# First loads in series, weight blocks in halves with own semaphores, and a new place for the third conditioning block, in a two-layer decoder trunk

**Profiler page.** How to read it: one execution, slowest core, us unless ns; L and a number is a source line. 1 busy time by engine, 2 the same in 40 slices (tenths; PEclk the granted TensorE clock), 3 DMA queues, 4 the chain that set the end, 5 groups by cost and what they waited for, 6 DMA issues and landing times.

```text
span 2133.1 us, 35473 instructions; the slowest of 8 cores (2118.4 to 2133.1 us)
## 1 busy us (share of the span) xinstructions
PE 1922.8 (90%) x11354; PEld 918.7 (43%) x11354; DVE 970.4 (45%) x1481; ACT 898.7 (42%) x1456; POOL 363.2 (17%) x324
## 2 busy tenths in 40 slices
PE   1789999789999999977899989989976999999997
PEld 0344555334444444434454444444432344444443
DVE  0345454575344343451334534624526744444446
ACT  0366555443121302452665665655665511111133
POOL 0320000330000000003433423333424300000000
PEclk7699999899999999988999999999988999999999
DMA  9702233424243442400111131131131422222004
GB/s 182 169 16 41 40 64 57 80 40 74 52 73 59 80 79 40 79 3 5 40 29 24 37 65 30 35 63 34 30 72 26 80 40 40 40 40 40 1 1 158
DMA packets 40674, 115.14 MB, mean 54 GB/s; under 512 B 7425, under 2 KB 26114, under 8 KB 36018
## 3 DMA queue, kind: packets, MB, share of 16 engines
q0 software_dynamic: 6080, 75.50, 20.8%
q1 hardware_dynamic: 34418, 37.37, 6.6%
HBM read 161.07 MB, written 8.39 MB: 79 GB/s over the span
## 4 chain that ended last, share of the span: by engine, by line
PE 76%; DVE 5%; issue 5%; DMA 4%; ACT 4%; SPq 2%; another core or an unknown queue 2%; POOL 2%; DVEq 0%; ACTq 0%; POOLq 0%
PE ps L448 21%; PE ps L430 20%; PE ps L688 4%; PE ps L739 4%; PE ps L604 3%; PE ps L754 3%; PE ps L534 3%; PE ps L700 3%; PE ps L716 3%; PE ps L777 3%; PE ps L557 3%; DVE U L1179 2%; PE ps L317 2%; DMA U<-U 2%
## 5 line engine op out<-in xcount | busy, mean ns | idle before, releaser
L430 PE MATMUL ps<-hTs,wsl 128*128 128x512 bf16 x1792 | 393.7, 380 | 9.8 <-DVE U L1200 7.2
L894 ACT ACTIVATE U<-ps 128x512 f32<-128x512 f32 x256 | 152.7, 596 | 482.9 <-PE ps L430 482.0
L448 PE MATMUL ps<-U 128*128 128x512 bf16 x1536 | 344.2, 379 | 0.0
L1212 DVE SCALAR_TENSOR_TENSOR xTs<-ps,modv,xTs 128x512 f32<-128x512 f32 x256 | 192.1, 751 | 234.7 <-PE ps L448 234.7
L1200 DVE SCALAR_TENSOR_TENSOR U<-ps,U 128x512 bf16<-128x512 f32 x256 | 177.0, 691 | 243.5 <-ACT U L894 243.1
L430 PEld LDWEIGHTS ps<-hTs,wsl 128*128 128x128 bf16 x1792 | 175.6, 98 | 224.2 <-issue 16.2
L1074 ACT ACTIVATE U<-ps 128x1024 bf16<-128x1024 f32 x224 | 226.7, 1021 | 58.8 <-PE ps L754 47.6
L448 PEld LDWEIGHTS ps<-U 128*128 128x128 bf16 x1536 | 149.2, 98 | 180.9 <-issue 2.6
L739 PE MATMUL ps<-U 128*128 128x256 bf16 (+1 forms) x1152 | 172.5, 274 | 12.0 <-DVE U L1433 11.5
L688 PE MATMUL ps<-hTs,wsl 128*128 128x512 bf16 x512 | 135.8, 393 | 15.1 <-DVE U L1394 14.9
L1412 DVE SCALAR_TENSOR_TENSOR xTs<-ps,modv,xTs 128x512 f32<-128x512 f32 x128 | 94.4, 749 | 102.7 <-PE ps L777 101.9
(11 more groups left out here) (134 smaller groups left out, 2128.9 us busy)
## 6 DMA issues: line engine op xcount, KB each, us to landing
wsl<-wblk POOLq DMA_DIRECT2D x27, 2048.0 KB, 16.5
U<-wblk POOLq DMA_DIRECT2D x8, 2048.0 KB, 15.9
U<-U SPq DMA_DIRECT2D x256, 64.0 KB, 2.0
xTs<-xT SPq DMA_DIRECT2D x4, 2048.0 KB, 21.6
outT<-xTs SPq DMA_DIRECT2D x32, 256.0 KB, 2.4
U<-U SPq DMA_DIRECT2D x256, 8.0 KB
hTs<-wblk POOLq DMA_DIRECT2D x1, 2048.0 KB, 33.5
U<-pos SPq DMA_DIRECT2D x4, 256.0 KB, 8.7
```

The costliest lines, as they stand in the source:

```text
L430: ins = pe.matmul(B.PS[b], w1[:, k * 1024 + j * 128:k * 1024 + (j + 1) * 128], B.hT[:, k, ts_(tb)], start=(k == 0), stop=(k == 7))
L448: ins = pe.matmul(B.PS[b], w2[:, j * 1024 + dch * 128:j * 1024 + (dch + 1) * 128], B.hid[:, j, ts_(tb)], start=(j == 0), stop=(j == 7))
L894: act.activation(B.msq[j % 2], B.PS[b], AF.Square).then_inc(*T.done("msq", l, g, tb, j))
L1212: dve.scalar_tensor_tensor(B.xT[:, dch, ts_(tb)], B.PS[b], gate[:, dch:dch + 1], B.xT[:, dch, ts_(tb)], ALU.mult, ALU.add).then_inc(*T.don ...
```

**Timings so far.**

| what | value |
|---|---|
| time, median of 3 runs | 2133.78 us |
| lowest run | 2132.3 us |
| profiled execution, its own time | 2134.17 us |
| its span, slowest core (the others 2118.4 to 2132.4) | 2133.1 us |
| TensorE busy, whole span | 1922.8 us (90%) |
| chain that ended last: TensorE's share | 76% |
| 0 to 54 us: TensorE busy, DMA share, granted clock | 8.01 us, 0.96, 0.79 |
| 54 to 80 us | 14.70 us, 0.57, 0.57 |
| 80 to 100 us | 18.46 us, 1.04, 0.78 |
| 100 to 125 us | 18.68 us, 0.32, 0.89 |
| 125 to 160 us | 33.14 us, 0.00, 0.98 |
| 160 to 200 us | 37.92 us, 0.08, 1.00 |

**Reference program.**

```python
D_MODEL, BATCH, SEQ, DEPTH = 1024, 8, 2048, 2          # D_FF = 4096
def reference(x, c, ...):
    c_act = jax.nn.silu(c)
    for i in range(DEPTH):
        mod = c_act @ ada_w[i] + ada_b[i]               # six blocks of 1024 columns
        shift_t, scale_t, gate_t, shift_c, scale_c, gate_c = [m[:, None, :] for m in jnp.split(mod, 6, axis=-1)]
        h = rmsnorm(x, norm_g[i, 0]) * (1.0 + scale_t) + shift_t
        y = gla_mixer(h, ...) if i % 2 == 0 else diff_mixer(h, ...)
        x = x + gate_t * y
        h = rmsnorm(x, norm_g[i, 1]) * (1.0 + scale_c) + shift_c
        x = x + gate_c * (jnp.square(jax.nn.relu(h @ mlp_w1[i])) @ mlp_w2[i])
    return rmsnorm(x, final_g)

def gla_mixer(h, w_in, w_a2, b_a, b_r, norm_g, w_o):    # layer 0
    q, k, v, r, a_lr = jnp.split(h @ w_in, ...)
    log_a = jax.nn.log_sigmoid(a_lr @ w_a2 + b_a) / 16   # decay gate, summed up along each chunk
    ...                                                  # chunked scan over the tokens, four heads
    o = rmsnorm(o, norm_g) * jax.nn.silu(r + b_r)
    return o @ w_o
```

**Modification.** x's first block is now loaded behind the four small loads, and GpSimd waits for it before it issues any weights. The first seven weight blocks are loaded as two halves of 4096 columns, each half with a semaphore of its own (their layout in HBM follows: a conditioning block is split by output columns, glaA into v and q/k, glaB into r and output projection). x's second, third and fourth block follow a glaA half, a glaB half and the other glaB half. The third conditioning block goes half into the free half of the second slot and half into the last quarter of h; its rows move from before the value projections of pass 0 to behind the decays, its columns to the end of that pass. The second half of glaB is issued only behind the first half of these rows. The sums of squares of x's third and fourth block move from the first chunk of a pass to its last, the squares of x's second block are shared between GpSimd and ScalarE, and the shifts follow the decays. The sum of squares of the first block comes ahead of the first conditioning block on TensorE and ScalarE.

```diff
@@ -111,6 +111,10 @@
     (1, 2, 0)[(i - 28) % 3] for i in range(28, NBLK)]
 W_BEFORE = [max((j for j in range(i) if SLOT[j] == SLOT[i]), default=None) for i in range(NBLK)]
 W_COUNT = [SLOT[:i + 1].count(SLOT[i]) for i in range(NBLK)]
+
+
+SPLIT = [BIDX[b] for b in (("ada", 0, 0), ("ada", 0, 1), ("ada", 0, 2), ("glaA", 0), ("glaB", 0), ("glaA", 1), ("glaB", 1))]
+H_COUNT = {i: sum(SLOT[j] == SLOT[i] for j in SPLIT if j <= i) for i in SPLIT}
 
 
 def w_free(i):
@@ -301,16 +305,21 @@
 
 
 def ada_weights(B, l, nb_, k, half):
-    if SLOT[BIDX[("ada", l, nb_)]] == 3:
-        return B.hT[:, k, 1024 + half * 512:1536 + half * 512]
+    if (l, nb_) == (0, 2):
+        return B.hT[:, k, 1536:2048] if half else B.wsl[1][:, 4096 + k * 512:4608 + k * 512]
+    if BIDX[("ada", l, nb_)] in SPLIT:
+        return B.wsl[SLOT[BIDX[("ada", l, nb_)]]][:, half * 4096 + k * 512:half * 4096 + k * 512 + 512]
     return B.wsl[SLOT[BIDX[("ada", l, nb_)]]][:, k * 1024 + half * 512:k * 1024 + half * 512 + 512]
 
 
 def pe_ada_rows(pe, T, B, free, l, nb_):
-    pe.wait_ge(B.wsem[SLOT[BIDX[("ada", l, nb_)]]], B.wval(BIDX[("ada", l, nb_)]))
+    blk = BIDX[("ada", l, nb_)]
+    pe.wait_ge(B.wsem[SLOT[blk]], B.wval(blk))
     pe.wait_ge(*T.need("cact"))
     pe.wait_ge(*T.need("ones"))
     for half in range(2):
+        if half and blk in SPLIT:
+            pe.wait_ge(B.hsem[SLOT[blk]], B.hval(blk))
         b = ada_bank(l, nb_, half)
         claim(pe, T, free, b, "modrow", l, nb_, half)
         for k in range(8):
@@ -466,9 +475,12 @@
     return [B.wsl[SLOT[BIDX[(name, it // 4)]]] for name in ("glaA", "glaB")]
 
 
-def pe_gla_weights(pe, T, B, name, g):
+def pe_gla_weights(pe, T, B, name, g, half):
     i = BIDX[(name, g)]
-    pe.wait_ge(B.wsem[SLOT[i]], B.wval(i))
+    if half:
+        pe.wait_ge(B.hsem[SLOT[i]], B.hval(i))
+    else:
+        pe.wait_ge(B.wsem[SLOT[i]], B.wval(i))
 
 
 def chunk(c):
@@ -525,6 +537,8 @@
 def pe_gla_out(pe, T, B, free, n, dchs):
 
     wB = gla_weights(B, n)[1]
+    if n % 4 == 0 and dchs[0] == 0:
+        pe_gla_weights(pe, T, B, "glaB", n // 4, 1)
     for dch in dchs:
         b = 4 + dch % 4
         claim(pe, T, free, b, "xg", n // 4, n % 4, dch)
@@ -634,12 +648,10 @@
             pe_gla_gates(pe, T, B, free, m)
         if n >= 1:
             pe_gla_out(pe, T, B, free, n - 1, range(6, 8))
-        if n == 0:
-            pe_ada_rows(pe, T, B, free, 0, 2)
         if n == 7:
             pe_norm(pe, T, B, free, 1, (0,))
         if then and m % 4 == 0:
-            pe_gla_weights(pe, T, B, "glaA", m // 4)
+            pe_gla_weights(pe, T, B, "glaA", m // 4, 0)
         for c in range(4):
             if now:
                 pe_gla_state(pe, T, B, free, n, c)
@@ -650,26 +662,30 @@
             if n == 7:
                 for k in range(2 * c, 2 * c + 2):
                     pe_norm_step(pe, T, B, free, 1, 1, k)
-            if c == 0 and n in (0, 1):
+            if c == 3 and n in (0, 1):
                 pe_norm(pe, T, B, free, 0, (n + 2,))
-        if n == 0:
-            pe_ada_columns(pe, T, B, free, 0, 2)
         if then:
             pe_gla_decays(pe, T, B, free, m)
+        if n == 0:
+            pe_ada_rows(pe, T, B, free, 0, 2)
+        if then and m % 4 == 0:
+            pe_gla_weights(pe, T, B, "glaA", m // 4, 1)
         for hh in range(2):
             if then:
                 wA = gla_weights(B, m)[0]
-                pe_gla_group(pe, T, B, free, "gq", "gqd", m, hh, wA, 1024, hh * 128)
-                pe_gla_group(pe, T, B, free, "gk", "gki", m, hh, wA, 1024, 256 + hh * 128)
+                pe_gla_group(pe, T, B, free, "gq", "gqd", m, hh, wA[:, 4096:8192], 512, hh * 128)
+                pe_gla_group(pe, T, B, free, "gk", "gki", m, hh, wA[:, 4096:8192], 512, 256 + hh * 128)
             if now:
                 pe_gla_ss(pe, T, B, free, n, hh)
         if n == -1:
             pe_norm(pe, T, B, free, 0, (1,))
         if then:
             if m % 4 == 0:
-                pe_gla_weights(pe, T, B, "glaB", m // 4)
+                pe_gla_weights(pe, T, B, "glaB", m // 4, 0)
             for jj in range(4):
                 pe_gla_group(pe, T, B, free, "gr", "grg", m, jj, gla_weights(B, m)[1], 512, jj * 128)
+        if n == 0:
+            pe_ada_columns(pe, T, B, free, 0, 2)
         if n in GLA_ADA_ROWS:
             pe_ada_rows(pe, T, B, free, 0, GLA_ADA_ROWS[n])
 
@@ -813,8 +829,8 @@
 
 def pe_program(pe, T, B):
     free = {}
+    pe_norm(pe, T, B, free, 0, range(1))
     pe_ada(pe, T, B, free, 0, 0)
-    pe_norm(pe, T, B, free, 0, range(1))
     pe_ada(pe, T, B, free, 0, 1)
     pe_gla(pe, T, B, free)
     pe_mlp(pe, T, B, free, 0)
@@ -868,7 +884,7 @@
     act.wait_ge(*T.need("tmp", n, tb, k))
     if n == 2 and tb == 0 and k == 0:
         act.wait_ge(*T.need("w1", 0, 3, 3, 7))
-    if n == 0 and tb == 2 and k == 0:
+    if n == 0 and tb == 3 and k == 0:
         act.wait_ge(*T.need("adaps", 0, 2, 1))
     act.activation(B.hT[:, k, ts_(tb)], tmp_buffer(B, n, tb, k), AF.Identity, bias=sh[:, k:k + 1]).then_inc(
         *T.done("h", n, tb, k))
@@ -1006,16 +1020,18 @@
                     act.wait_ge(*T.need("go", m - 2, c))
                 act.activation(B.vtok[m % 2][:, c, :], B.PS[GLA_BANK["gv", m, c]], AF.Copy).then_inc(
                     *T.done("vtok", m, c))
-            if c == 1 and early:
-                act_rstd(act, T, B, 0, n + 2)
+        if early:
+            act_rstd(act, T, B, 0, n + 2)
+        if then:
+            act_gla_decays(act, T, B, m, 0)
+            act_gla_decays(act, T, B, m, 1)
         if early:
             for k in range(4):
                 act_shift(act, T, B, 0, n + 2, k)
+        if n == 0:
+            act_ada(act, T, B, 0, 2)
         if now:
             act_gla_squares(act, T, B, n, 0)
-        if then:
-            act_gla_decays(act, T, B, m, 0)
-            act_gla_decays(act, T, B, m, 1)
         if early:
             for k in range(4, 6):
                 act_shift(act, T, B, 0, n + 2, k)
@@ -1032,6 +1048,8 @@
                 act_shift(act, T, B, 1, 0, k)
             act_rstd(act, T, B, 1, 1)
         if n == -1:
+            for k in range(0, 8, 2):
+                act_square(act, T, B, 0, 1, k)
             act_rstd(act, T, B, 0, 1)
         for jj in range(4):
             if then:
@@ -1115,10 +1133,10 @@
 def act_program(act, T, B):
     act.wait_ge(B.smsem, 16)
     act.activation(B.cact[:], B.sm[:, SM_C:SM_C + 8], AF.Silu).then_inc(*T.done("cact"))
-    act_ada(act, T, B, 0, 0)
     for k in range(0, 8, 2):
         act_square(act, T, B, 0, 0, k)
     act_rstd(act, T, B, 0, 0)
+    act_ada(act, T, B, 0, 0)
     act_ada(act, T, B, 0, 1)
     for k in range(8):
         act_shift(act, T, B, 0, 0, k)
@@ -1300,8 +1318,6 @@
         if early:
             for k in range(4):
                 dve_scale_norm(dve, T, B, 0, n + 2, k)
-        if n == 0:
-            dve_ada(dve, T, B, 0, 2)
         for hh in range(2):
             if then:
                 dve.wait_ge(*T.need("gq", m, hh))
@@ -1324,6 +1340,8 @@
         if now:
             for hh in range(2):
                 dve_gla_gated(dve, T, B, n, hh)
+        if n == 0:
+            dve_ada(dve, T, B, 0, 2)
         if n == 7:
             for k in range(4, 8):
                 dve_scale_norm(dve, T, B, 1, 0, k)
@@ -1494,17 +1512,34 @@
 
 
 
+def pool_half(pool, T, B, name, half):
+
+    i = BIDX[name]
+    if half == 0 and W_BEFORE[i] is not None:
+        pool.wait_ge(*T.need(*w_free(W_BEFORE[i])))
+    if name == ("glaA", 1):
+        pool.wait_ge(*T.need("h", 0, 3, 7))
+    if name == ("glaB", 0) and half:
+        pool.wait_ge(*T.need("adaps", 0, 2, 0))
+    src = B.wblk_d[i][:, half * 4096:half * 4096 + 4096]
+    sem = (B.wsem, B.hsem)[half][SLOT[i]]
+    if name == ("ada", 0, 2) and half:
+        pool.dma_start(out=B.hT[:, :, 1536:2048], in_=src.rearrange("p (k c) -> p k c", k=8)).then_inc(sem, 16)
+    elif name == ("ada", 0, 2):
+        pool.dma_start(out=B.wsl[1][:, 4096:8192], in_=src).then_inc(sem, 16)
+    else:
+        pool.dma_start(out=B.wsl[SLOT[i]][:, half * 4096:half * 4096 + 4096], in_=src).then_inc(sem, 16)
+
+
 def pool_weights(pool, T, B, first, last):
     for i in range(first, last):
+        if i in SPLIT:
+            pool_half(pool, T, B, BLOCKS[i], 0)
+            pool_half(pool, T, B, BLOCKS[i], 1)
+            continue
         if W_BEFORE[i] is not None:
             pool.wait_ge(*T.need(*w_free(W_BEFORE[i])))
-        if BLOCKS[i] == ("glaA", 1):
-            pool.wait_ge(*T.need("h", 0, 3, 7))
-        if SLOT[i] == 3:
-            pool.dma_start(out=B.hT[:, :, 1024:2048], in_=B.wblk_d[i].rearrange("p (k c) -> p k c", k=8)).then_inc(
-                B.wsem[3], 16)
-        else:
-            pool.dma_start(out=B.wsl[SLOT[i]], in_=B.wblk_d[i]).then_inc(B.wsem[SLOT[i]], 16)
+        pool.dma_start(out=B.wsl[SLOT[i]], in_=B.wblk_d[i]).then_inc(B.wsem[SLOT[i]], 16)
 
 
 def pool_rotate_sum(pool, T, B, h, g):
@@ -1540,10 +1575,18 @@
```

(57 more changed lines are left out.)

**Forecast.** The prediction took the kernel's start to be bound by DMA and TensorE nearly always busy from the value matmuls on: 2133.8 - 18 + 1 = 2117 us, a 0.8% gain, the same by 2%. No range was given; the other side was 2140 us.

**After the run.** New time over old: 0.9933, so faster.

The changed kernel takes 2119.82 us (median; 2133.1 us before, with one run more than in the table of the kernel before). The ratio is 0.9933, with a 95% interval of 0.9911 to 0.9956: 13.3 us off, clear of noise and well within 2%.

The account below looks back on a forecast made before the run.

Parts of the forecast that it names:

- x near 12 us, second conditioning rows done near 48 us: Kernel start: x's first block, loaded alone, lands near 12 us; the second conditioning block's rows end near 48 us, not 65.8.
- 28.5 us forecast: Kernel start: the first conditioning block's weights land near 28.5 us, at 16.5 us per weight block.
- What follows the rows until the values was taken as unchanged, 18.2 us: From the second conditioning rows' end to the value matmuls: still 18.2 us, so values start at 66 us, 18 us earlier.
- New waits were put at 1 us: Within a pass: later squares and shifts of x's third and fourth blocks add an estimated 1 us of waits.
- The third conditioning block's 6.5 us of rows move and stay 6.5 us: Third conditioning block: its 6.5 us of rows only move within the next pass, which began at 112.39 us.
- The way to the other side: Next two passes: the output weights' half, waiting for the third block's rows, stalls them over 20 us: 2140 us; no chance given.
- A microsecond saved ahead of the values is one saved at the end: From the value matmuls at 84.03 us on, TensorE is nearly always busy, so time saved before them is saved at the end.
- the predicted 17: Whole kernel: 18 us saved ahead of the value matmuls, less 1 us of new waits, from 2133.8 to 2117 us.

**Why the prediction was right.**

The prediction said 2117 us, no change by 2%; measured were 2119.82 us and a ratio of 0.9933 (0.9911 to 0.9956). The main cause is the one it named. Before, x's first block was loaded beside weight blocks and took 50.2 us; with nothing beside it, it takes about 11 us, and what hung on it moves up. With only that done (small loads first, x's first block alone, whole weight blocks, all else as before) the first value matmuls began at 61.5 to 64.9 us instead of 82.3 to 84.9, nearly as early as with the whole change (58.8 to 63.1). That the number came out within 3 us is partly luck: two terms were wrong by 4 to 7 us each, in opposite directions.

That the gain lasts beyond the first projections takes the same for x's second block. With the first block alone in series, the second took 42.1 us beside weights and the first full GLA pass (pass 0) began at 101.6 to 104.9 us; with one wait more, which keeps the next weights back until it has landed, at 87.4 to 91.7 us (111.0 to 113.7 before, 85.7 to 90.1 with the whole change). The halves with semaphores of their own and the new place of the third conditioning block are not needed for this; with them, and without the wait for x's first block, the last GLA pass began 8 us earlier than before, with everything 17 to 24 us earlier, and with the two waits alone (whole weight blocks) 21 to 23 us earlier.

Point by point:

- **x near 12 us, second conditioning rows done near 48 us.** Right: the squares start at 13.82 us and the rows end at 47.27 us. The first conditioning block was later than the 28.5 us forecast (its second half's rows start at 32.31 us), which cost nothing to be seen: TensorE waited for the second block's weights after that (0.69 and 2.13 us).
- **What follows the rows until the values was taken as unchanged, 18.2 us.** Too long: 61.77 - 47.27 = 14.5 us. Eight scalings by VectorE took 9.89 us before because GpSimd squared x's second block at the same time; that block now comes later, and they take 5.39 us. So 22.3 us were saved at this point, not 18.
- **New waits were put at 1 us.** This is the term that was mis-sized, by the same two engines. GpSimd's squares of x's third block now meet VectorE's scaling of the second. On the slowest core one scaling lasted over 8 us, TensorE stood idle for 7.75 us ahead of the gate matmuls, and the lead over the kernel before fell from 23.1 us at the start of pass 0 to 17.3 us at the start of pass 1. With GpSimd held until VectorE is done, no scaling lasted over 0.76 us and pass 0 took 44.7 us on every core instead of up to 54.7. So the meeting cost the slowest core about 8 us (52.7 us instead of 44.7), of which about 2 us were made up because the pass is otherwise shorter than on the slowest core before (46.8 us). The lead of 17.3 us at pass 1 agrees with the predicted 17 only because this loss and the surplus of 4 to 5 us ahead of pass 0 nearly cancel.
- **The third conditioning block's 6.5 us of rows move and stay 6.5 us.** They shrank: 16 matmuls from 118.85 us on take 3.6 us, one every 0.22 us, at a granted clock of 1.00 (the 2.4 GHz level), instead of one every 0.4 us at 0.55 (near the 1.2 GHz level). They now stand behind busy TensorE work (18.2 of the 20.9 us ahead of them); before, TensorE had been busy for 2.5 of the 5.7 us ahead of them, with a wait of 1.96 us just before.
- **The way to the other side: the late half of the output weights stalls the next passes.** It did not happen. That half is issued at 121.29 us, and the output matmuls at 142.81 us start without idle time.
- **A microsecond saved ahead of the values is one saved at the end.** Not through pass 0, where 5.8 us were lost; from there on nearly: the lead is 17.3 us at pass 1 and 16.6 us at the last pass (393.05 against 376.50 us, slowest core of each). Behind that, the rest of the program took 1726.5 to 1742.3 us on the cores before and 1732.7 to 1743.1 us after, so its scatter covers the 3 us between 16.6 and 13.3. What makes that scatter is open.

**What to carry to other kernels.**

Give the load that everything waits for the DMA engines to itself, and then look at the next load of the same kind: holding the weights back until x's first block had landed brought the first values forward by some 20 us, and the same wait for its second block brought pass 0 forward by another 14. With the first wait alone the last pass began only 8 to 9 us earlier than before, and finer weight blocks and new places added some 3 us to the two waits. Before moving elementwise work of GpSimd, look at what VectorE does in that stretch, on every core: where the two met, pass 0 took 45 to 48 us on some cores and 52 to 55 us on the others, and the slowest core sets the time. That a total time gets shorter by keeping the two engines apart was not shown: the start of the last pass came up to 10 us earlier, but in the total that was lost in the scatter.

**What was unexpected of the hardware.**

**One VectorE instruction waited through eight of GpSimd.** VectorE's scalings of x (128x512 f32, two such inputs in SBUF), 0.75 us alone, took 1.52 us where they took turns with GpSimd's squares (whose eight then took 10.35 us instead of 8.01); but on four cores in one run and three in another a single scaling lasted 8.4 to 9.1 us, and GpSimd went through its eight at full speed. Which of the two happens differed from core to core, and between the two runs of the same kernel (cores 2, 4, 5 and 6 in one; 0, 2 and 6 in the other). The Trainium skill, "SBUF — State Buffer", section "SBUF: two separate sides", says that the two engines share a port pair as an exclusive lock, and that the one that comes second is blocked for the whole instruction of the other. The traces agree with the lock, but the wait was eight instructions long, not one: each of the seven long scalings ended about half a microsecond behind GpSimd's last square. Nor does the first start decide: five of the seven are recorded as starting 0.02 to 0.55 us before GpSimd's first square, and turns were taken at a start inside that range too (0.48 us before, core 0 of the first run). What decides between turns and such a wait stays open.

**A load of x beside weights took about four times as long.** 2 MB of x took 50.2 us beside the first weight blocks and 42.1 us beside later ones, 9.1 to 11.2 us alone. In the first 180 us of the kernel before, the weights' queue moved 10.49 MB in 1616 packets (6.5 KB each, written) and SyncE's 9.03 MB in 4656 (1.9 KB). The Trainium skill, "DMA: Bandwidth & Descriptors", section "Queues, rings and completion order", says that each DMA engine takes turns between its queues packet by packet. The sizes here fit that, with the smaller packets getting the smaller share, if the packets that the profile counts are those of the page; no run varied the packet size, so it is not shown to be the reason.
